# Halo chunks of a hybrid decoder block: transposed by DMA instead of by TensorE

### Which function is being tuned?

```python
h = _rmsnorm(x, norm_g[l])
proj = jnp.einsum('bsd,dn->bsn', h, w_in[l])          # 1024 -> 10240
a_u, a_v, a_gate, b_qkv, b_gate, g_a, g_b = jnp.split(proj, split_pts, axis=-1)
ya = _gmlp_sgu(a_u, a_v, a_ws[l], a_bs[l], a_ln_g[l], a_ln_b[l]) * jax.nn.silu(a_gate)
ya = jnp.einsum('bsc,cd->bsd', ya, w_oa[l])
qkv = b_qkv.reshape(bsz, seq, B_NPAT, 3, B_HEADS, B_HEAD_DIM)
yb = _dilated_mixture(qkv, b_qn_g[l], b_kn_g[l]).reshape(bsz, seq, B_WIDTH)
yb = jnp.einsum('bsc,cd->bsd', yb * jax.nn.silu(b_gate), w_ob[l])
merged = jax.nn.sigmoid(g_a) * ya + jax.nn.sigmoid(g_b) * yb
x = x + jnp.einsum('bsd,de->bse', merged, w_out[l])
```

### Which lines change?

Halo chunks are no longer transposed by TensorE and copied by VectorE: a DMA transpose on SyncE's queue goes from `hb` straight to `hTh`. SyncE waits for the one before to land ahead of each. VectorE writes `hb` again only when the transpose (own: TensorE's, halo: the DMA) of two chunks earlier is over. Readers of halo chunks wait for the DMA's semaphore. Own chunks stay as they were. The numbers from which the build orders the work are new as well.

```diff
@@ Order.chunk
-        self.op("hb", "V", 1.32, 0.1, (("rd", n + 1), ("tp", n + 1 - NHB), ("gc", 1)), slot=slot)
-        tp = self.op("tp", "T", 0.5, 0.2, (("hb", n + 1), ("ci", 1)), take=1, spare=1)
-        self.op("hT", "V", 0.72, 1.15, (("tp", n + 1),), src=tp, gives=True, t0=ci, halo=halo)
+        self.op("hb", "V", 1.32, 0.1, (("rd", n + 1), ("tp", min(NCH, n + 1 - NHB)), ("hx", n + 1 - NHB - NCH), ("gc", 1)), slot=slot)
+        if halo:
+            self.op("hx", "S", 0.6, 0.2, (("hb", n + 1), ("hx", n - NCH)), t0=ci)
+        else:
+            tp = self.op("tp", "T", 0.5, 0.2, (("hb", n + 1), ("ci", 1)), take=1, spare=1)
+            self.op("hT", "V", 0.72, 1.15, (("tp", n + 1),), src=tp, gives=True, t0=ci)
...
-LATE = {"a1": 1.8, "ac": -1.8, "bg": 8.4, "bn": -6.4, "ev0": -3.2, "ev1": 6.9, "ex": -3.8, "ez": 5.6,
+LATE = {"a1": 4.8, "ac": -1, "bg": 8.6, "bn": -7.3, "ev0": -2.8, "ev1": 4.1, "ex": -1.3, "ez": 11.8,
...
-SPARE = {"a1": 0, "bg": 2, "fo": 0, "gp": 1, "qk": 0, "sc": 1, "sp": 2, "tp": 1, "ug": 0, "v": 0}
+SPARE = {"a1": 0, "bg": 1, "fo": 2, "gp": 1, "qk": 0, "sc": 1, "sp": 2, "tp": 2, "ug": 0, "v": 0}
...
-LINK = {"x": 1.45, "gs": 0.9, "ci": 0.4, "cb": 0.9, "cm": 1.7, "wv": 6.5, "wo": 6.5}
+LINK = {"hx": 3.1, "x": 1.45, "gs": 0.9, "ci": 0.4, "cb": 0.9, "cm": 1.7, "wv": 6.5, "wo": 6.5}
@@ order_of_work
-    o.credit = 1
+    o.credit = 2
...
-            nq, after = o.step(n + 1, 2, 3)
+            nq, after = o.step(n + 1, 1, 3)
@@ Program
+    def wait_turned(self, q, n):
+
+        q.wait_ge(self.sem["hT_ok"], min(n, NCH))
+        if n > NCH:
+            q.wait_ge(self.sem["hx_in"], 16 * (n - NCH))
@@ sync_program
+            elif kind == "hx":
+                q.wait_ge(S["hb_ok"], NCH + i + 1)
+                if i:
+                    q.wait_ge(S["hx_in"], 16 * i)
+                nc.sync.dma_start_transpose(out=self.hTh[:, :, one.t0 * 128:(one.t0 + 1) * 128], in_=self.hb[(NCH + i) % NHB][:]).then_inc(
+                    S["hx_in"], 16)
@@ tensor_program: qk (v and, in Order, qk, v and gp in the same way)
-                q.wait_ge(S["hT_ok"], o.chunks_in(one.halo, one.t0, one.t0 + one.n))
+                self.wait_turned(q, o.chunks_in(one.halo, one.t0, one.t0 + one.n))
@@ vector_program: hb
-                    q.wait_ge(S["tp_mm"], i + 1 - NHB)
+                    q.wait_ge(S["tp_mm"], min(NCH, i + 1 - NHB))
+                if i >= NHB + NCH:
+                    q.wait_ge(S["hx_in"], 16 * (i + 1 - NHB - NCH))
```

More of the change, by code:

```diff
@@ L149, in chunk, with turned @@
         self.op("rd", "P", 1.1, 0.05, (("rms", n + 1),))
-        self.op("hb", "V", 1.32, 0.1, (("rd", n + 1), ("tp", n + 1 - NHB), ("gc", 1)), slot=slot)
-        tp = self.op("tp", "T", 0.5, 0.2, (("hb", n + 1), ("ci", 1)), take=1, spare=1)
-        self.op("hT", "V", 0.72, 1.15, (("tp", n + 1),), src=tp, gives=True, t0=ci, halo=halo)
+        self.op("hb", "V", 1.32, 0.1, (("rd", n + 1), ("tp", min(NCH, n + 1 - NHB)), ("hx", n + 1 - NHB - NCH), ("gc", 1)), slot=slot)
[4 more added lines that the diff above has]
+            self.op("hT", "V", 0.72, 1.15, (("tp", n + 1),), src=tp, gives=True, t0=ci)
         (self.halo_at if halo else self.own_at)[ci] = n + 1
+    def turned(self, n):
+        return (("hT", min(n, NCH)), ("hx", n - NCH))
     def chunks_in(self, halo, t0, t1):
@@ L168, in qk @@
         qk = self.op("qk", "T", 1.73 if wide else 0.46, 0,
-                     ((load.kind, load.i + 1), ("hT", self.chunks_in(halo, t0, t0 + n)), ("sc", self.scores_before(s))),
+                     ((load.kind, load.i + 1), *self.turned(self.chunks_in(halo, t0, t0 + n)), ("sc", self.scores_before(s))),
                      take=1, spare=1, **where)
@@ L195, in v_tile @@
         before = max([m for (s2, g2), m in self.pairs_of_group.items() if g2 == g and s2 < s], default=0)
-        v = self.op("v", "T", 0.45 * len(blocks), 0, ((load.kind, load.i + 1), ("hT", tokens), ("pv", before)), take=1, spare=1,
+        v = self.op("v", "T", 0.45 * len(blocks), 0, ((load.kind, load.i + 1), *self.turned(tokens), ("pv", before)), take=1, spare=1,
                     hp=hp, p=p, step=s, g=g, blocks=tuple(blocks))
@@ L308, in gate @@
         load = self.loads[w][0]
-        gp = self.op("gp", "T", 1.73, 0, ((load.kind, load.i + 1), ("hT", self.chunks_in(False, g * 512, g * 512 + 512))),
+        gp = self.op("gp", "T", 1.73, 0, ((load.kind, load.i + 1), *self.turned(self.chunks_in(False, g * 512, g * 512 + 512))),
                      take=1, spare=1, p=p, g=g)
@@ L605 @@
 )
-DMA_SEMS = ("cf_in", "id_in", "cb_in", "cm_in", "g_in", "wv_in0", "wv_in1", "aws_in", "bsb_in", "wo_in0", "wo_in1")
+DMA_SEMS = ("hx_in", "cf_in", "id_in", "cb_in", "cm_in", "g_in", "wv_in0", "wv_in1", "aws_in", "bsb_in", "wo_in0", "wo_in1")
 class Program:
@@ L921, in tensor_program @@
                     first = T - 128 * d if halo else 128 * d * (cb - 1)
-                    q.wait_ge(S["hT_ok"], o.chunks_in(halo, first, first + 128 * d))
+                    self.wait_turned(q, o.chunks_in(halo, first, first + 128 * d))
                     src = self.hTh if halo else self.hTo
@@ L1144, in vector_program @@
                 tv = ps[:].bitcast(BF16).rearrange("p (k t) -> p k t", k=8)
-                dst = self.hTh if one.halo else self.hTo
-                ve.tensor_copy(dst[:, :, one.t0 * 128:(one.t0 + 1) * 128], tv).then_inc(S["hT_ok"], 1)
+                ve.tensor_copy(self.hTo[:, :, one.t0 * 128:(one.t0 + 1) * 128], tv).then_inc(S["hT_ok"], 1)
             elif kind == "qn":
```

### What did one profiled run look like?

One profiled execution on the slowest core, in us unless ns is written; L12 is line 12 of the kernel. 1 busy time (PEld: TensorE's weight loads), 2 busy tenths in 40 slices (PEclk: granted clock), 3 DMA queues, 4 the chain that ended last, 5 costly groups with the idle time before them and its releaser, 6 DMA issues.

```text
span 944.4 us, 20538 instructions; the slowest of 8 cores (939.1 to 944.4 us)
## 1 busy us (share of the span) xinstructions
PE 905.7 (96%) x7160; PEld 522.4 (55%) x7264; DVE 634.7 (67%) x924; ACT 505.5 (54%) x875; POOL 180.7 (19%) x240
## 2 busy tenths in 40 slices
PE   2799999999999999999999999999999999999998
PEld 1445666656666666566756684454444444444443
DVE  4667878766665878875779887898778633333343
ACT  4568876666665757766577846854333322222100
POOL 5631211000000000000001000114444434333200
PEclk9899999999999999999999999999999999999999
DMA  9897531311212122211102722011212396532297
GB/s 252 209 224 193 130 95 35 60 43 35 46 24 58 23 55 38 47 25 34 24 13 32 105 48 33 1 44 25 45 26 38 61 203 119 118 85 67 81 303 263
DMA packets 34324, 79.34 MB, mean 84 GB/s; under 512 B 3888, under 2 KB 5040, under 8 KB 34224
## 3 DMA queue, kind: packets, MB, share of 16 engines
q0 software_dynamic: 15216, 26.61, 19.2%
q1 hardware_dynamic: 16560, 43.00, 14.3%
q10 hardware_dynamic: 2448, 8.40, 3.3%
HBM read 87.83 MB, written 16.78 MB: 111 GB/s over the span
## 4 chain that ended last, share of the span: by engine, by line
PE 91%; DMA 4%; issue 2%; DVE 1%; POOL 1%; ACT 1%; SPq 0%; POOLq 0%; DVEq 0%; ACTq 0%
PE pb L907 21%; PE pb L1014 15%; PE pb L925 13%; PE pb L1000 12%; PE pb L961 9%; PE pb L1022 6%; PE pb L981 5%; PE pb L952 5%; PE pb L937 3%; PE pb L913 2%; DMA xt<-xh 2%; DMA xt<-xo 1%; DMA wr<-w_in 1%; PE pb L898 1%; PE pb L991 1%
## 5 line engine op out<-in xcount | busy, mean ns | idle before, releaser
L907 PE MATMUL pb<-hTo,wr 128*128 128x512 bf16 x733 | 177.7, 382 | 5.8 <-issue 1.9
L1065 ACT ACTIVATE E<-pb 128x512 bf16<-128x512 f32 x192 | 102.6, 596 | 30.1 <-PE pb L937 29.5
L819 POOL DMA_DIRECT2D wr<-w_in x68 | 37.6, 554 | 411.2 <-PE pb L907 225.8
L907 PEld LDWEIGHTS pb<-hTo,wr 128*128 128x128 bf16 x768 | 71.4, 98 | 80.6 <-issue 4.0
L1000 PE MATMUL pb<-hTo,wr 128*128 128x512 bf16 x501 | 110.3, 379 | 0.6
L925 PE MATMUL pb<-wr,hTo 128*128 128x128 bf16 x1536 | 107.4, 222 | 0.0
L1050 ACT ACTIVATE sq<-pb 128x512 bf16<-128x512 f32 (+1 forms) x120 | 70.3, 586 | 61.6 <-PE pb L907 60.9
L925 PEld LDWEIGHTS pb<-wr,hTo 128*128 128x128 bf16 x1536 | 97.5, 120 | 4.4
L1057 ACT ACTIVATE lr<-pb,cf 128x512 f32<-128x512 f32 (+1 forms) x120 | 81.0, 675 | 32.2 <-PE pb L913 16.5
L1000 PEld LDWEIGHTS pb<-hTo,wr 128*128 128x128 bf16 x512 | 49.9, 98 | 59.5
L1173 DVE TENSOR_TENSOR E<-E,cbf 128x512 bf16<-128x512 bf16 x192 | 72.3, 422 | 13.7 <-ACT E L1065 12.7
(11 more groups left out here) (88 smaller groups left out, 1353.8 us busy)
## 6 DMA issues: line engine op xcount, KB each, us to landing
wr<-w_in POOLq DMA_DIRECT2D x68, 256.0 KB, 4.7
xt<-xo SPq DMA_DIRECT2D x16, 512.0 KB, 8.8
xt<-xh SPq DMA_DIRECT2D x16, 512.0 KB, 5.0
gl<-gates SPq DMA_DIRECT2D x32, 256.0 KB, 3.6
xf<-xo ACTq DMA_DIRECT2D x16, 512.0 KB, 5.8
out<-ot SPq DMA_DIRECT2D x16, 512.0 KB, 5.4
gates<-gs SPq DMA_DIRECT2D x24, 256.0 KB, 2.2
gates<-early SPq DMA_DIRECT2D x8, 256.0 KB, 15.0
```

Of the source, the lines that this page charges most:

```text
L907: ins = tn.matmul(ps[:, 0:one.n], w[:, kc, :], src[:, kc, one.t0:one.t0 + one.n], start=(kc == 0), stop=(kc == 7))
L1065: sc.activation(self.E[i % NE][:, h].rearrange("p b c q -> p (b c q)"), self.bank[one.src.banks[h][1]][:], AF.Exp, scale=8.0).then_inc(S[" ...
```

### How long did it take before?

| what | before |
|---|---|
| TensorE matmul busy | 905.7 us, 96% of the span |
| VectorE busy | 634.7 us, 67% |
| ScalarE busy | 505.5 us, 54% |
| chain that ended last, share of TensorE | 91% |
| TensorE's transposes (L898), 32 groups of 8 | 22.2 us busy; 20.4 us idle before them, 7 waits for hb (L1140) |
| VectorE's copies to hTh (L1146) | 16, median 691 ns, 56.7 to 185.9 us |
| halo loads xt<-xh | 16 of 512 KB, 5.0 us median to landing |

### What happened to the run time?

Change in run time: +0.4%.

The changed kernel is slower by 0.4%: 948.78 us median of 7 runs against 943.98 us for the kernel before beside it. The ratio is 1.004, 95% interval 1.0028 to 1.0052, so about 3.8 us (2.6 to 4.9). The profiled execution took 948.13 us, with a span of 946.8 us on its slowest core.

What follows compares the result with a forecast made beforehand. The prediction took TensorE to bound the kernel and summed 943.7 - 7.2 (transposes removed) + 2 (new waiting) to about 938.5 us, 8 times in 10 between 933 and 953; faster 0.60, same 0.10, slower 0.30.

Steps and rivals of the forecast that it cites:

- TensorE bounds the kernel: Whole span: TensorE busy in 96% and carrying 91% of the chain; work leaving its queue shortens the end almost one for one.
- Sixteen groups of transposes at 0.45 us: TensorE's queue: 16 of the 32 groups of eight transposes leave it, 0.45 us each, saving 7.2 us.
- the last twelve transposes would fit between their chunks: Last twelve halo chunks: written some 9 us apart in about 105 us, first read in a later step, so their transposes fit.
- the danger: First four halo chunks: chunks 14 to 12 follow about 5 us apart, with DMA engines full between 56 and 88 us.
- 1 to 3 us of new waiting there: First four halo chunks: expected new waiting of 1 to 3 us, entered as +2 in the sum.
- an estimate of 5 to 8 us for a transpose: Each 256 KB DMA transpose: estimated at 5 to 8 us, beside a plain 512 KB halo load's 5.0 us.
- The time of need: First read of hTh in the kernel before: taken to be the first value matmul, at 73.02 us.
- The new order: Other work shifted by the new order: amounts the rows don't price, counted as zero.
- The strongest way to the other side: First four transposes, serial, 12 us or more each beside loads: end some 20 us late, about 957 us; slower overall 0.30.

### Why was the prediction wrong?

The main cause: TensorE stood still for 11.6 us ahead of its first read of a halo chunk. That chunk's DMA transpose landed 17.6 us after SyncE began to issue it, at 55.13 us, and TensorE was free to read the chunk 6.2 us after the issue. With the first four halo chunks back on TensorE and the other twelve left to DMA, the kernel took 936.33 us, ratio 0.9909 to the kernel before, with no wait for a transpose at all.

The transpose was late because it ran beside GpSimd's loads of projection weights. With those loads held until it had landed, it landed after 9.9 us and TensorE's wait fell to 4.3 us; with SyncE's stores of gate values moved out of its way as well, 6.9 us and 2.0 us. The delay has two parts. For about 10 us the loads and stores that SyncE had issued earlier drained beside the weight loads, and hardly a packet of the transpose moved. Plain transfers were as late at that place in the kernel before: a halo load issued at 54.76 us landed after 17.8 us, a store issued at 55.19 us after 19.1 us. Then the transpose's 1,056 small packets passed slowly beside weight packets: the DMA engines moved 166 GB/s from 65 to 71 us, where they had moved 227 from 55 to 65 us.

**What was right.** TensorE bounds the kernel, and work taken out of its queue shortens the end. Sixteen groups of transposes at 0.45 us, 7.2 us, was forecast as the saving. In the kernel with twelve by DMA, twelve groups are 5.4 us and the new order of work alone measured 1.5 us; together 6.9 us, and 8.6 us were measured (interval 6.6 to 10.7). That the last twelve transposes would fit between their chunks held too: none of them stops TensorE. And the danger was looked for in the right place, at the first four chunks, beside full DMA engines.

**The step that failed** is the term "1 to 3 us of new waiting there" at the first four chunks, which rested on an estimate of 5 to 8 us for a transpose; the wait measured 11.6 us and the transpose 17.6. The estimate came from a plain halo load of 512 KB that lands in 5.0 us. That is a median over the whole span, and it was used in the one stretch whose DMA share stood at 1.01: the three halo loads issued there, from 56 to 72 us in the kernel before, landed after 16.9 us in the median. For transposes outside the crowded stretch the estimate held or was too high: 3.1 to 5.3 us where no weight packet moved, 5.6 to 7.9 us with 144 to 231 of them moving. The first transpose had 887 weight packets beside it.

The time of need was misplaced too. The prediction named as the reader a value matmul at 73.02 us; in the kernel before a key projection reads the first halo chunk at 59.52 us. By the row at 73.02 us, a landing at 72.7 us would have been in time.

**The sum with measured terms**, an estimate from rows. Less transposing, -7.2 us. The wait, +11.6 us. TensorE's return at the lower clock: eight matmuls took 3.34 us instead of 1.73, and the eight of 128 columns ahead of them 0.80 instead of 0.44, +2.0 us. The new order, -1.5 us. That is +4.9 us; +3.8 us were measured, interval 2.6 to 4.9. The clock had no term in the prediction: here the gap cost 2.0 us more than its own length.

**The strongest way to the other side**, a transpose of 12 us or more beside the loads, was named, and its condition came about for the first transpose. Its price, 957 us, was too high, since it took four such transposes in a row. Only the first met a crowd of weight loads; the second landed in 5.3 us and the third in 3.1, and VectorE's longest wait for a transpose, 10.9 us, ran beside TensorE's own instead of adding to it.

**What it was not.** A first-use cost: with a small transpose issued earlier, that one took 1.27 us to issue and the first halo chunk still 16.4 us to land. The gate stores ahead of it in SyncE's queue, taken alone: moved behind it, they freed the issue (1.62 us instead of 10.31), yet it landed after 18.4 us and the kernel took 950.64 us; the halo loads ahead of it were not moved in any kernel. The new order of work: alone it measured 942.68 us, ratio 0.9984.

**A DMA conflict moves with the loads.** Holding the weight loads until the first transpose had landed brought the kernel to 944.66 us, level with before, because the held loads then met the second transpose, which took 12.8 us, and TensorE waited 4.3 us for weights. With the gate stores moved too it took 952.84 us: three weight loads landed after 24.5 us in the median, where those issued from 56 to 72 us in the kernel before took 11.4, and TensorE waited 13.3 us for weights on the slowest core. Of the kernels tried, the time came back only in the one where the early chunks have no DMA transpose.

On the Trainium skill, "Advanced Engine Details and Errata", section "X-Bar Transpose (TRN2)": it says that transpose DMAs on this chip are as fast as regular ones. The landings here agree: 256 KB were transposed in 3.1 us at best, where plain 256 KB loads of gate values landed in 3.1 us in the median, and the first transpose's 17.6 us stand beside the plain transfers' 17.8 and 19.1 us in the kernel before. The rate does not: with the gate stores moved behind the transpose, so that its packets and weight packets passed side by side from 59 to 69 us, both queues together moved 123 GB/s, where the kernel before moved 229 from 56 to 72 us, and there the measurement decides.

What stays open is how the two kinds of transfer slow each other inside the DMA engines. Where SyncE's queue carries plain transfers, its packets and the weight packets pass about one for one (785 and 786 from 56 to 72 us in the kernel before). If the small packets of a transpose also had to take such turns, they would pass slowly; that is argued, not shown, and it would not explain stretches in which few packets of either move at all (118 in 2 us).

### What carries over to other kernels?

Price a transfer in the stretch where it will run and next to what will be in flight there, not by its median over the span; a chain of sixteen transfers with 4.8 us as a median lost the whole gain in its first one, and the kernel before already showed 17 us for a plain load at that place. Look for the first reader of what is moved, not for a later one. Give a DMA transpose only those tiles whose first use lies well behind, and leave the ones needed at once on the engine that transposed them before: here twelve of sixteen by DMA were 8.6 us faster than before, all sixteen 3.8 us slower. When a wait is cured by delaying other transfers, look where these land next, since both cures that held the weight loads back handed the wait on to the weights.

### What was not expected of the hardware?

While the packets of a DMA transpose move beside weight loads from GpSimd's queue, the two together move less than plain transfers and weight loads do: 166 GB/s from 65 to 71 us in the changed kernel, 123 from 59 to 69 us with the gate stores moved behind the transpose, 114 from 67 to 75 us with the weight loads held back, 96 from 69 to 85 us with both, against 229 from 56 to 72 us in the kernel before. Within these stretches 2 to 4 us passed at 71, 48 and 13 GB/s; without a weight load 935 small packets passed in 2 us. At the 13 GB/s the two queues kept less than 7% of 16 engines busy (4.6% and 2.1%), about one engine's worth, while transfers of both stood unfinished for 20 us and more. A second surprise: issuing a transpose can hold SyncE for 10.31 us where 1.24 us is the median, and the loads and stores behind it in SyncE's order wait that long as well; no plain transfer of the same kernel took SyncE more than 1.14 us to issue.
